# Attention's transposes placed one by one between dense products

### Which function is being tuned?

```python
mod = silu(c) @ w_ada + b_ada                       # shift, scale, gate
h = rms_norm(x, norm_g) * (1 + scale) + shift
q, k, v, g_attn, u, v_s, g_sgu = split(h @ w_in)
# attention: blocks of 128 queries, 256 keys, band 0 <= t-s < 128, a sink per head
probs = softmax(concat([scores, sink]))[..., :-1]
attn = (probs @ v) * silu(g_attn)
# gating: chunks of 128 tokens, w_s per group
sgu = u * (tril(w_s) @ layer_norm(v_s) + b_s) * silu(g_sgu)
x = x + gate * (concat([attn, sgu]) @ w_out)
out = rms_norm(x, final_g)
```

### What was edited?

The four transposes of a step are no longer issued in a row between values and scores. `between` is called behind every dense product: for a step at (group, kc) it issues one transpose behind each of the products 2kc-3 to 2kc of that group, so product 2kc+1 and then values and scores follow. The waits stay at the first of the four, the signal at the last. Three steps with kc of 0 or 1 keep the row, now ahead of values.

```diff
-            def turn(i):
-                e.wait_ge(act_n, 4 * i + 4)
-                if i >= 1:
-                    e.wait_ge(dve_pt, 2 * i)
-                for k in range(4):
-                    t = e.transpose(out=PT[:, k, :], in_=P[:, i % 3, k, 0:128], identity=ident)
-                t.then_inc(pe_T, 1)
+            def turn(i, k):
+                if k == 0:
+                    e.wait_ge(act_n, 4 * i + 4)
+                    if i >= 1:
+                        e.wait_ge(dve_pt, 2 * i)
+                t = e.transpose(out=PT[:, k, :], in_=P[:, i % 3, k, 0:128], identity=ident)
+                if k == 3:
+                    t.then_inc(pe_T, 1)
...
             def attend(s):
+                if 0 <= s - 2 < NU and 2 * STEP_POS[s][1] < 4:
+                    for k in range(4):
+                        turn(s - 2, k)
                 if 0 <= s - 3:
                     values(s - 3)
-                if 0 <= s - 2 < NU:
-                    turn(s - 2)
                 if s < NU:
                     scores(s)
+
+            def between(g, m):
+
+                for s, (sg, kc) in enumerate(STEP_POS):
+                    if sg == g and 2 * kc >= 4 and 0 <= s - 2 < NU and 0 <= m - (2 * kc - 3) < 4:
+                        turn(s - 2, m - (2 * kc - 3))
...
                     for h in range(2):
                         m = mm(bank(2 * pr(g) + h), w[:, kc, sl(j)], hT[:, kc, 128 + h * 512:640 + h * 512],
                                kc == 0, kc == 15)
+                        between(g, 2 * kc + h)
                     if kc < 15:
                         beside(g, kc)
...
                             m = mm(bank(2 * pr(g) + t), aT[:, kc, sl(b)], w[:, kc], kc == 0, kc == 15)
+                            between(g, 16 * t + kc)
                             if t == 0 and kc < 15:
                                 beside(g, kc)
```

### Where does the old version spend its time?

One profiled execution on the slowest core, in us unless ns is written; L12 is line 12 of the kernel. 1 busy time (PEld: TensorE's weight loads), 2 busy tenths in 40 slices (PEclk: granted clock), 3 DMA queues, 4 the chain that ended last, 5 costly groups with the idle time before them and its releaser, 6 DMA issues.

```text
span 555.8 us, 9075 instructions; the slowest of 8 cores (550.6 to 555.8 us)
## 1 busy us (share of the span) xinstructions
PE 494.7 (89%) x2938; PEld 233.7 (42%) x2938; DVE 279.7 (50%) x524; ACT 187.8 (34%) x535; POOL 133.4 (24%) x154
## 2 busy tenths in 40 slices
PE   0245899969999999999999999999999998999992
PEld 0242444334444466444444444444444443444440
DVE  1343414636100026655565665767668646765543
ACT  0656460010000015265642433445553533122121
POOL 6121600000000023001001011203003535577661
PEclk9999799979999999999999999999999999999998
DMA  8999999999999999999997984196999940644414
GB/s 213 218 261 262 159 155 156 152 159 148 165 150 147 159 136 144 162 153 159 160 157 114 112 120 75 22 132 95 180 158 225 179 153 18 251 186 153 151 77 152
DMA packets 61922, 85.13 MB, mean 153 GB/s; under 512 B 1546, under 2 KB 58018, under 8 KB 58548
## 3 DMA queue, kind: packets, MB, share of 16 engines
q0 software_dynamic: 56048, 55.61, 74.0%
q1 hardware_dynamic: 4644, 28.36, 14.5%
q10 hardware_dynamic: 1184, 0.57, 0.6%
HBM read 131.69 MB, written 8.45 MB: 252 GB/s over the span
## 4 chain that ended last, share of the span: by engine, by line
PE 68%; DMA 18%; DVE 4%; issue 3%; POOL 2%; ACT 2%; another core or an unknown queue 1%; DVEq 0%; ACTq 0%; POOLq 0%; SPq 0%
PE pp L892 66%; DMA ring<-w_ada 6%; DMA ring<-w_out 4%; DMA aT<-x 4%; DMA hTa<-ln_g 2%; PE pp L1010 1%; DMA hTa<-x 1%; ACT vn L505 1%; POOL hTa L483 1%; DVE hTa L636 1%; DVE aT L633 1%; ACT cacta L621 0%; POOL sb_rstd L404 0%; POOL aT L457 0%
## 5 line engine op out<-in xcount | busy, mean ns | idle before, releaser
L892 PE MATMUL pp<-hTa,ring 128*128 128x512 bf16 x768 | 175.8, 386 | 2.2 <-DVE hTa L633 1.9
L892 PE MATMUL pp<-ring,aT 128*128 128x512 bf16 x512 | 113.3, 379 | 3.5 <-DVE tnha L636 1.7
L892 PEld LDWEIGHTS pp<-hTa,ring 128*128 128x128 bf16 x768 | 74.2, 99 | 96.6 <-issue 16.5
L892 PEld LDWEIGHTS pp<-ring,aT 128*128 128x128 bf16 x512 | 49.1, 98 | 62.5 <-issue 6.1
L578 ACT ACTIVATE sb_P<-sb_P,sb_rden 128x128 bf16<-128x128 bf16 x128 | 40.9, 390 | 91.1 <-DVE sb_rden L777 91.0
L892 PE MATMUL pp<-ring,hTa 128*128 128x512 bf16 x256 | 57.2, 379 | 0.0
L587 ACT ACTIVATE sb_P<-pp,sb_nmax 128x129 bf16<-128x129 f32 x128 | 45.5, 370 | 30.5 <-DVE sb_nmax L770 30.5
L483 POOL TENSOR_TENSOR hTa<-hTa 128x512 f32<-128x512 f32 x31 | 50.8, 1661 | 15.9 <-DMA hTa<-x 12.3
L621 ACT ACTIVATE cacta<-hTa 128x512 bf16<-128x512 f32 x32 | 20.2, 631 | 68.3 <-POOL hTa L483 65.9
L892 PEld LDWEIGHTS pp<-ring,hTa 128*128 128x128 bf16 x256 | 24.2, 98 | 30.6 <-issue 2.7
L938 PE MATMUL pp<-sb_ident,aT 128*128 128x128 bf16 x144 | 15.2, 290 | 22.6 <-DVE aT L633 22.6
(11 more groups left out here) (136 smaller groups left out, 533.7 us busy)
## 6 DMA issues: line engine op xcount, KB each, us to landing
ring<-w_ada POOLq DMA_DIRECT2D x9, 2048.0 KB, 39.8
ring<-w_in POOLq DMA_DIRECT2D x5, 2048.0 KB, 45.2
aT<-x SPq DMA_DIRECT2D x9, 1024.0 KB, 11.2
ring<-w_out POOLq DMA_DIRECT2D x4, 2048.0 KB, 29.3
hTa<-x SPq DMA_DIRECT2D x8, 1024.0 KB, 5.4
y<-hTa SPq DMA_DIRECT2D x7, 1024.0 KB, 4.2
ring<-w_in POOLq DMA_DIRECT2D x12, 512.0 KB, 46.4
vn<-w_ada POOLq DMA_DIRECT2D x3, 2048.0 KB, 53.3
```

What stands on the lines that cost most here:

```text
L892: return e.matmul(out, lhsT=lhs, rhs=rhs, start=start, stop=stop)
```

### What were the times without the change?

| | before |
|---|---|
| median of 3 runs | 560.33 us (559.78 to 561.66) |
| profiled execution | 557.3 us; span 555.8 us on the slowest core (550.6 to 555.8) |
| TensorE matmul busy | 494.7 us, 89% of the span |
| VectorE busy | 279.7 us, 50% |
| ScalarE busy | 187.8 us, 34% |
| GpSimd busy | 133.4 us, 24% |
| chain that ended last | 68% TensorE, 18% DMA, 4% VectorE |

### Faster or slower?

New time over old: 1.0073, so slower.

The changed kernel took 565.01 us (median of 14 runs, 561.33 to 568.68) against 561.10 us for the kernel before in the same rounds (14 runs, 558.67 to 564.70). The ratio is 1.0073, with a 95% interval of 1.0052 to 1.0095, so 2.9 to 5.3 us are lost, about 4.1 us (the ratio isn't the quotient of the two medians). In some executions, whatever the kernel, the cores of one half of the chip or of both show a lower granted clock and the time is several per cent longer; all times here, those of the experiments too, are of the other executions. The profiled execution took 565.95 us, its span on the slowest core is 564.4 us; TensorE is busy 493.3 us (87% of the span), VectorE 278.4 us (49%).

A forecast was written before the change was run, and what follows sets the result against it. TensorE was taken to bound the kernel from about 240 to 421 us. Waits losing 5.3 us against 1.4 us saved gave +3.9 us; taking a little less, it predicted 563.7 us, range 560.6 to 566.0.

The forecast's parts named there:

- the transposes themselves bring little: On TensorE's queue: a transpose costs about 0.06 us wherever it stands, so what is removed is small.
- one pause per step is saved: At a switch of the weights' shape on TensorE: 0.09 us saved per step, about 1.4 us if 15 steps run free.
- The wait in the v groups: First transpose waits for VectorE's second masking product: 0.55 us lost in each of four groups without a gate row, 2.2 us.
- The step at which values waited already: Step of 359.49 us, where TensorE waits 0.58 us already: four products now stand behind that wait, 0.87 us more.
- Four steps in the two gate stages: Steps with values at 266.00, 283.54, 385.47 and 418.61 us: 0.44 to 0.90 us to spare, about 2.2 us lost together.
- The sum up to the output stage: All steps ahead of the output stage: 5.3 us lost against 1.4 us saved, net +3.9 us.
- the output stage moves along unchanged: Output stage: it starts with the last gate group and moves along, so the net stays +3.9 us.
- a faster signal: VectorE's signal to TensorE, taken as about 0.25 us, may be faster, so a little less than +3.9 us was forecast.

### Why was the prediction right?

The main cause is the wait for the one buffer of PT, the block of transposed probabilities. A step's first transpose overwrites it and needs VectorE's two masking products of the step before. The change issues that transpose four dense products earlier, and VectorE isn't done by then: TensorE waited 5.2 us in eight places behind the first scores, where it had waited 0.6 us in one. With a second buffer for PT and the transposes still single, these waits vanish and the stretch from the first to the last scores falls from 226.5 us to 221.5 us, below the 223.4 us of before. The kernel then took 558.85 us, beside 560.68 us for the one before (ratio 0.9991, 0.9966 to 1.0016).

Point by point:

- **That the transposes themselves bring little** (about 0.06 us each, wherever they stand) was right. One costs about 0.055 us between dense products and in a row behind one. With all four in a row at the place of the first, each step took the same time as with single ones, within 0.04 us, and the kernel 562.59 us, 1.0055 of before. The Trainium skill, page "TensorE: Matmul & The Clock Gate", section "Back-to-back issue gap", gives 134 cycles for a matmul of 128 columns taken by itself, at 2.4 GHz an estimate of 0.056 us; the trace agrees with 0.055 us, at a granted clock that reads 9 tenths of full speed or more in that stretch. The same section gives about 81 ns for a stream in which each such matmul has its own weight load; here each has one, and the trace shows 0.055 us instead.
- **That one pause per step is saved** was right in its size; the saving comes by the order of transposes ahead of values and not by the single placing. The forecast was 0.09 us in 15 steps, 1.4 us; measured were 0.10 to 0.11 us in 14 steps, 1.49 us. With the order alone changed the kernel took 558.02 us, 0.9961 of before.
- **The wait in the v groups** (v of the gating branch, one step at the end of each group) was forecast as 0.55 us in each of the four groups that hold no gate row, 2.2 us. It cost 0.40 to 0.42 us, 1.64 us together, and 0.19 us in one group with a gate row that was not counted. VectorE's signal was taken as 0.25 us late, which is what the trace before shows for values (end at 359.23 us, start at 359.49 us); for a transpose it took 0.15 us (end at 316.20 us, start at 316.35 us).
- **The step at which values waited already**, 0.58 us before the change, lost 1.07 us; 0.87 us were forecast. Four steps in the two gate stages lost 2.45 us (0.19, 0.63, 0.82 and 0.81); 2.2 us were forecast.
- **The sum up to the output stage** was 5.3 us lost against 1.4 us saved, +3.9 us; measured were 5.40 us against 1.49 us, +3.91 us. Its terms erred in both directions, so that the sums agree so closely is partly luck.
- **That the output stage moves along unchanged** was wrong. The first output group gave 0.54 us back and the steps behind it 0.21 us, so the stretch ends at +3.16 us. Before, TensorE waited 0.29 us for GpSimd's and 0.42 us for VectorE's part of the spatial mixing there; in the changed kernel only 0.46 us for GpSimd's are left. The likely reason is that VectorE goes on with that work while TensorE waits 0.80 us at the step before, so that a part of the delay replaces a later wait: with a second buffer for PT, where the step before has no such wait, the wait for VectorE's part is there again with 0.47 us.

The predicted 563.7 us took off a little from the sum for a faster signal; measured were 565.01 us against 561.10 us, about 4.1 us by the ratio (2.9 to 5.3 us). The attention stretch shows 3.16 us of them, on every core. The mean span over all cores grew by 3.45 us (556.04 to 559.49 us), so the remainder sits in how far the slowest core falls behind the others; whether the change has a part in it is open. That the whole came out so near the forecast is luck in so far as 0.75 us given back in the output stage and this remainder, neither of them forecast, nearly cancel.

### What carries over to other kernels?

Before an instruction is moved forward in a queue, read for each of its waits how long ago the signal came: here the masking product had been done for 0.26 to 5.3 us when values started, and with the move a step needs 1.33 us (1.18 us from the first transpose to values, 0.15 us for the signal). Every step with 1.14 us or less lost time, every step with 1.33 us or more lost none. A buffer that was deep enough at the old place isn't at the new one. The Trainium skill, page "Perfetto Trace Analysis", section "Optimization Strategy", says that a gap that repeats on the engine that should be full can mean too few buffers; the trace agrees, with the same 0.35 to 0.36 us in four v groups, gone with a second buffer. And what such a change saves may come from a side effect of it: here the order of two small blocks, transposes ahead of values, was worth 0.10 to 0.11 us in most steps, without the move.

### What did the runs show of the hardware?

On TensorE a transpose with 128x128 weights follows a dense product of 128x128 weights without a pause (it starts at 310.47 us, behind eight products of 0.216 us from 308.74 us), and a dense product follows it without one (four transposes in a row take 0.24 us from their start to that of the dense product, 472.07 to 472.31 us). A pause of about 0.1 us stands where the weights change their shape: ahead of values (128x64 weights; 0.31 us from the start of the last dense product at 317.22 us to values at 317.53 us, of which the product takes 0.215 us) and behind scores (64x128; 0.32 us from 311.13 to 311.45 us, of which the scores themselves take about 0.24 us, an estimate from the 0.12 us between the starts of their two pairs). Values to scores takes 0.34 us, as values to transposes did. Whether the shape itself causes the pause, or something that changes with it, such as the number of columns moved, no run separates. In this kernel a small block of another shape had its pauses whatever stood beside it, and the transposes, of the same shape as the dense products, were best put next to these. VectorE's signal reached a transpose on TensorE 0.15 us after the recorded end of the masking product.
